# Stationary-weight matmuls that stream their tokens in descending order

## What was changed

In `tile_unit` alone, the token axis of the moving operand and of the PSUM destination both get a step of -1. Each output column gets the same products in the same order of accumulation and lies where it did. Counts, sizes, weights and semaphores stay.

```diff
                     whi, wlo = w_hi[:, slot, k * P:(k + 1) * P], w_lo[:, slot, k * P:(k + 1) * P]
-                    nc.tensor.matmul(ps[:, bank, :], whi, hi[:, k, :], start=(n == 0), stop=False)
-                    nc.tensor.matmul(ps[:, bank, :], whi, lo[:, k, :], start=False, stop=False)
-                    mm = nc.tensor.matmul(ps[:, bank, :], wlo, hi[:, k, :], start=False, stop=(n == DC - 1))
+                    nc.tensor.matmul(ps[:, bank, ::-1], whi, hi[:, k, ::-1], start=(n == 0), stop=False)
+                    nc.tensor.matmul(ps[:, bank, ::-1], whi, lo[:, k, ::-1], start=False, stop=False)
+                    mm = nc.tensor.matmul(ps[:, bank, ::-1], wlo, hi[:, k, ::-1], start=False, stop=(n == DC - 1))
                 mm.then_inc(unit_done, 1)
```

## The computation

```python
def first_block(x, ...):
    x = x + 0.5 * swiglu_ffn(rmsnorm(x, ffn1_norm), ffn1_w_gate, ffn1_w_up, ffn1_w_down)   # D_FF = 2816
    x = x + hybrid_mixer(rmsnorm(x, mix_norm), w_in, ...)          # proj = h @ w_in; NSA and GLA attention; @ w_out
    x = x + 0.5 * swiglu_ffn(rmsnorm(x, ffn2_norm), ffn2_w_gate, ffn2_w_up, ffn2_w_down)
    return rmsnorm(x, final_norm)

def hybrid_layer(x, ...):                                          # the second block
    proj = rms_norm(x, norm_pre_g) @ w_in                          # u_a, z_a, q, k, v, o, z_b, gates, g_a, g_b
    y_a = pooling branch; y_b = mLSTM branch in both directions
    merged = sigmoid(g_a + b0) * (y_a @ w_proj_pool) + sigmoid(g_b + b1) * (y_b @ w_proj_mlstm)
    return x + rms_norm(merged @ w_out, norm_post_g)
```

## The kernel as it stood

| what | value |
|---|---|
| median of 3 runs | 1675.93 us |
| the profiled execution: its own time is that of its span | span 1672.3 us |
| TensorE matmul (PE) busy | 1650.1 us, 99% of the span, 7820 matmuls |
| weight loads (PEld, beside PE) busy | 1338.8 us, 80% |
| VectorE, ScalarE, GpSimd busy | 717.9, 645.7, 649.3 us (43%, 39%, 39%) |
| DMA | 149.28 MB, mean 89 GB/s |
| mean granted TensorE clock | 0.997 |

### One profiled run, no edit

The page is one execution under the profiler, slowest core; times in us unless marked ns, Lnnn a source line. Parts: engine busy times, 40 slices in busy tenths (PEclk is TensorE's granted clock), DMA queues, the critical chain, the costliest instruction groups (busy, mean ns, idle before and its releaser), DMA issues.

```text
span 1672.3 us, 22225 instructions
## 1 busy us (share of the span) xinstructions
PE 1650.1 (99%) x7820; PEld 1338.8 (80%) x7820; DVE 717.9 (43%) x1149; ACT 645.7 (39%) x1001; POOL 649.3 (39%) x278
## 2 busy tenths in 40 slices
PE   7999999999999999999999999999999999999998
PEld 6888888887887668888888888888888888888886
DVE  4333330205535866333332033577678641553222
ACT  5322331323425763333232133573544522444433
POOL 3444444443332024444444444433322324444444
PEclk9999999999999999999999999999999999999999
DMA  4322222325221002223223233222112112332322
GB/s 168 101 100 91 97 100 88 101 88 176 76 88 64 2 1 88 90 99 100 91 98 101 88 99 103 89 88 76 63 63 75 63 63 91 123 101 88 101 92 97
DMA packets 41955, 149.28 MB, mean 89 GB/s; under 512 B 4784, under 2 KB 4912, under 8 KB 41648
## 3 DMA queue, kind: packets, MB, share of 16 engines
q1 hardware_dynamic: 40112, 142.37, 25.6%
q10 hardware_dynamic: 1792, 6.21, 1.1%
HBM read 145.41 MB, written 2.10 MB: 88 GB/s over the span
## 4 chain that ended last, share of the span: by engine, by line
PE 93%; issue 4%; DVE 1%; POOL 1%; ACT 1%; DVEq 0%; POOLq 0%; ACTq 0%
PE ps L516 21%; PE ps L517 21%; PE ps L518 21%; PE ps L622 5%; PE ps L623 5%; PE ps L624 5%; PE ps L1030 1%; PE ps L1018 1%; PE ps L772 1%; POOL w_lo L471 1%; PE ps L796 1%; PE ps L786 1%; PE ps L936 1%; PE ps L938 1%; PE ps L937 1%
## 5 line engine op out<-in xcount | busy, mean ns | idle before, releaser
L471 POOL TENSOR_TENSOR w_lo<-w_raw,w_hi 128x1024 fp32r<-128x1024 f32 x262 | 634.4, 2422 | 928.1 <-ACT w_hi L1163 921.5
L1163 ACT ACTIVATE w_hi<-w_raw 128x1024 fp32r<-128x1024 f32 x260 | 275.7, 1061 | 891.6 <-PE ps L518 650.5
L516 PE MATMUL ps<-h_hi,w_hi 128*128 128x512 f32 x1040 | 407.8, 392 | 2.3 <-POOL w_lo L471 1.8
L517 PE MATMUL ps<-h_lo,w_hi 128*128 128x512 f32 x1040 | 405.6, 390 | 0.0
L518 PE MATMUL ps<-h_hi,w_lo 128*128 128x512 f32 x1040 | 405.6, 390 | 0.0
L516 PEld LDWEIGHTS ps<-h_hi,w_hi 128*128 128x128 f32 x1040 | 195.7, 188 | 46.4 <-issue 2.8
L518 PEld LDWEIGHTS ps<-h_hi,w_lo 128*128 128x128 f32 x1040 | 195.7, 188 | 41.0
L517 PEld LDWEIGHTS ps<-h_lo,w_hi 128*128 128x128 f32 x1040 | 195.6, 188 | 40.0
L516 PE MATMUL ps<-n_hi,w_hi 128*128 128x512 f32 x512 | 207.0, 404 | 0.0
L517 PE MATMUL ps<-n_lo,w_hi 128*128 128x512 f32 x512 | 202.7, 396 | 0.0
L518 PE MATMUL ps<-n_hi,w_lo 128*128 128x512 f32 x512 | 202.7, 396 | 0.0
(11 more groups left out here) (327 smaller groups left out, 1845.0 us busy)
## 6 DMA issues: line engine op xcount, KB each, us to landing
w_raw<-in_units SPq DMA_DIRECT2D x262, 512.0 KB, 3.3
x<-in_x SPq DMA_DIRECT2D x4, 512.0 KB, 6.7
w<-in_w ACTq DMA_DIRECT2D x1, 2048.0 KB, 7.8
out<-scr SPq DMA_DIRECT2D x8, 256.0 KB, 2.0
scr<-proj ACTq DMA_DIRECT2D x8, 128.0 KB, 3.0
inv_count<-in_inv_count ACTq DMA_DIRECT2D x1, 1024.0 KB, 5.0
const<-in_const SPq DMA_DIRECT2D x1, 772.0 KB, 9.6
cbias<-in_cbias ACTq DMA_DIRECT2D x1, 512.0 KB, 9.9
```

The lines of the kernel that those rows point to most:

```text
L471: nc.gpsimd.tensor_tensor(w_lo[:, slot, :], w_raw[:, slot, :], w_hi[:, slot, :].bitcast(F32), ALU.subtract).then_inc(w_lo_done, 1)
L516: nc.tensor.matmul(ps[:, bank, :], whi, hi[:, k, :], start=(n == 0), stop=False)
L517: nc.tensor.matmul(ps[:, bank, :], whi, lo[:, k, :], start=False, stop=False)
L1163: nc.scalar.activation(w_hi[:, slot, :], w_raw[:, slot, :], ACT.Copy).then_inc(w_hi_done, 1)
```

## Measured

The edit cost 1.2% of the run time.

The changed kernel takes 1695.36 us (median of 4 runs, 1693.78 to 1697.87), the kernel before 1676.07 us (median of 4 runs). The ratio is 1.0124, with a 95% interval of 1.0109 to 1.0138: slower by some 19 us.

What follows compares the result with a forecast made beforehand. The prediction took TensorE to bound the kernel: 1675.9 us plus 4752 matmuls times zero gave about 1676 us, range 1669 to 1700 us.

Steps and rivals of the forecast that it cites:

- The sum: Whole kernel: 1675.9 us plus 4752 matmuls times zero, about 1676 us; within 0.2% had chance 0.58.
- rival: `tile_unit` matmuls: descending neighbours read or written less well, each of 4752 pays; 1690 us; slower by over 0.2%: 0.34.
- The 3 ns: Estimated fixed start cost on each of the 4752 matmuls in `tile_unit`; adds 14 us, giving 1690 us.
- the bound: TensorE bounds the kernel; the three changed lines, about 1053 us, hardly wait, so their cost goes almost whole into the end.
- 4752 matmuls times zero: The three changed lines in `tile_unit`: turning the direction adds nothing to any of their 4752 matmuls.
- the 0.227 us: Even distance between 18 matmul starts on TensorE, 199.83 to 203.91 us; nothing in the rows tied it to direction.

## Review

### Why the prediction was right in its range and wrong in its likeliest case

The prediction put 1676 us as the likeliest case, with a range of 1669 to 1700 us and 34% for slower. The kernel took 1695.36 us: in the range, but on the side of its rival. The sum itself gave nothing of the 19 us; the range held because its upper end lay above the rival's 1690 us. The 3 ns behind that figure came from no row, so that it landed near is luck.

**The main cause.** Reading the moving operand's 512 columns from the last to the first makes the matmuls of `tile_unit` that stream h (h_hi, h_lo: the first block's normalized tokens, split in two parts) start 233.4 ns apart instead of 226.9 ns. 3120 of these on a TensorE that is busy 99% of the span give +20 us, and the measured difference of the medians is 19.3 us. With the reads alone turned the kernel took 1696.47 us (ratio 1.0125, 1.0102 to 1.0148); with the PSUM writes alone turned it took 1674.67 us (0.9996, 0.9986 to 1.0006). So turning the reads is the cause, and turning the writes is free.

**Right: the bound.** The claim that TensorE bounds the kernel and that any cost of these matmuls goes almost whole into the end held. The idle time before the largest group was 2.3 us before and 2.1 us after, the chain's shares stayed at 93% PE, and the sum of steps (+22 us) agrees with the growth of the span (+21.2 us).

**Wrong: "4752 matmuls times zero".** This is the step that failed. It rested on "nothing in these rows says that the 0.227 us depends on the direction". That was true of the rows, but silence of the rows was taken for a value of zero. What the runs showed in place of the zero is 6.4 ns on each of the 3120 matmuls that stream h and 1.6 ns on each of the 1536 that stream n (n_hi, n_lo: the second block's normalized tokens). The rows did hint that 0.227 us isn't a fixed property of the instruction: n stood at a mean duration of 404 ns beside 392 ns on h with the same shape, and in the trace the starts of n were 232.8 ns apart. Such a difference asks for a look at how the operands are read, and that is just what the change touches.

**The rival: right side, wrong size and wrong count.** It said that descending neighbours might be read or written less well and that each of the 4752 matmuls pays, with 3 ns as an estimate (14 us). Measured were 6.4 ns on the 3120 matmuls that read h, but only 1.6 ns on the 1536 that read n. The likely reason for the uneven price was in the trace before: n was at the slow pace (232.8 ns) already, and had little to lose. No run turned n with its operands placed as h's were, so this is not shown. Shown is that in an ascending stream the pace depends on the places of the two operands of a matmul within 256 bytes: on each partition h and the weights begin 128 bytes past a multiple of 256; n, the attention output o, the merged tokens m and the hidden features hid begin on a multiple. With hid, n, o and m moved up by 128 bytes, so that they lie as the weights do, and everything ascending, their steps fell to 227 ns and the kernel took 1659.92 us (ratio 0.9903, 0.9886 to 0.9919). With the weights moved by 128 bytes instead, h slowed to 232.5 ns and n and hid sped up to 227.5 and 226.7 ns. With h moved by one word of 4 bytes, in the changed kernel, the 48 matmuls that still stream h in ascending order went from 226.9 to 237.6 ns. What the change gave away on h is thus a bonus of 6 ns that in these runs only an ascending stream with like-placed operands had.

**The page that the prediction named.** The Trainium skill, "PSUM — Partial Sum Buffer", section "Specifications (TRN2)", says that a non-contiguous access pattern slows matmuls significantly. For a step of -1 the runs show no such cost on the PSUM side: with the writes alone turned the ratio was 0.9996. The Trainium skill, "SBUF — State Buffer", section "Door 1: The DMA port swizzle", says that consecutive accesses to the same 16-byte line go at full bandwidth. By that rule a descending read should be free, as its neighbours share lines just as well; 233.4 against 226.9 ns on h differs from that by 3%.

**What stays open.** Why no descending read had the fast pace is not shown. Three starting places were tried and none was fast (233.4 to 236.7 ns), but other places, and places of the weights other than 128 bytes past a multiple of 256, were not tried with a descending read. With h moved by one word its descending steps were 235.6 ns, less than the 237.6 ns of its ascending ones; so whether the direction costs by itself, or only in that it takes the stream out of its fast place relative to the weights, isn't settled. The rhythms differ too: the slow ascending steps of n and hid jumped mostly between 228 and 241 ns, the descending ones of h were almost all 233 or 234 ns. Whether the 6.4 ns are paid once per matmul or spread over its 512 columns was not measured either: all streams turned had 512 columns.

### What to carry to other kernels

When one group of equal instructions shows two paces in the trace, find out what sets the pace before costing a change to its operands. In a kernel that lives on back-to-back fp32r matmuls, compare the byte addresses of stationary and moving operands: 128 bytes of padding took 16 us off this one. Where both operands lie alike, keep the moving operand ascending: turning it cost 6.4 ns of 227 there, and 1.6 ns (n) or 4.0 ns (o) of 233 where they lay 128 bytes apart. If a result is wanted in reverse order, reverse it on the PSUM side, which cost nothing here.

### What the runs showed of the hardware that was not expected

- The steps of 512-column fp32r matmuls with a weight load between each two were 227 ns for ascending reads when both operands lie alike within 256 bytes, and 232 to 233 ns when they lie 128 bytes apart. It worked from either side (moving n, hid, m and o: 232.8 to 227.3 ns on n; moving the weights: 226.9 to 232.5 ns on h), and also with the roles exchanged, where m is stationary (mean of one 395 to 389 ns).
- One word is enough: with h moved by 4 bytes, ascending reads of h went from 226.9 to 237.6 ns (48 matmuls), and those where h is stationary from 227.1 to 232.4 ns (192 matmuls).
- The Trainium skill, "TensorE: Matmul & The Clock Gate", section "Step-by-step: what each phase is for", says that TensorE reads the moving operand and the weights through two independent ports, and that loading the next weights takes no bandwidth from the running matmul. Here the load starts about 3 ns after a matmul and takes 188 ns of its 227, and the pace of the matmuls changed with the place of the one operand relative to the other. By the page's rule the place of the weights should not matter to the running matmul. That the two reads disturb each other is the likely reading, not a shown one.
- A descending write to PSUM, accumulating over 24 matmuls, cost nothing: ratio 0.9996.
- The slow ascending pace is no constant. Single steps of hid in `down`, code that no run turned, alternate between about 229 and 238 ns before; in the changed kernel they run through some eight values from 228 to 241 ns, and their mean went from 233.3 to 232.4 ns.
